# Feed-forward input weights loaded in pieces of 512 columns: 12 DMAs in place of 22

### What does this kernel compute?

```python
D_MODEL, D_FF = 1024, 2816

def reference(x, ..., w_ffn_in, w_ffn_out):
    ...
    x = x + rmsnorm(merged @ w_out[l], norm_post_mix[l])
    h2 = rmsnorm(x, norm_pre_ffn[l])
    gate, up = jnp.split(h2 @ w_ffn_in[l], 2, axis=-1)   # w_ffn_in: 1024 x 5632
    y = (jax.nn.silu(gate) * up) @ w_ffn_out[l]          # w_ffn_out: 2816 x 1024
    x = x + rmsnorm(y, norm_post_ffn[l])
    return x
```

### What does the change do?

The gate and up weights are cut into pieces of 512 columns in place of 256 (the last pair has 256), so `Wfi` comes in 12 DMAs, 10 of them twice as large. A row of a piece, the contiguous run that one packet carries, is 2 KB read and 1 KB written in place of 1 KB and 512 B. TensorE waits for a pair of pieces every fourth block in place of every second. The points at which GpSimd issues them are renumbered: 2 pieces at first (was 4), then up to 6, 9, 11 and 14 pieces (was 11, 16, 21 and 26), then the rest. The `Wfo` pieces stay as they are; 8 pieces may still be outstanding.

```diff
             wpieces = []
-            for q in range(NJB // 2):
+            NWI = -(-NJB // 4)
+            for q in range(NWI):
                 for half in range(2):
-                    c0 = half * DFF + q * 256
-                    wpieces.append((Wfi[:, :, c0:c0 + 256], w_fi_v[:, :, c0:c0 + 256]))
+                    c0 = half * DFF + q * 512
+                    c1 = min(c0 + 512, (half + 1) * DFF)
+                    wpieces.append((Wfi[:, :, c0:c1], w_fi_v[:, :, c0:c1]))
             for q in range(NJB // 2):
                 wpieces.append((Wfo[:, 2 * q:2 * q + 2, :], w_fo_v[:, 2 * q:2 * q + 2, :]))
...
-                pn = 4
+                pn = 2
...
-                                for i in range(pn, TP_AT[c] + 6):
+                                for i in range(pn, TP_AT[c] // 2 + 4):
                                     load_w(i)
-                                pn = max(pn, TP_AT[c] + 6)
+                                pn = max(pn, TP_AT[c] // 2 + 4)
...
-                        if jb % 2 == 0:
-                            weights(ti, jb)
+                        if jb % 4 == 0:
+                            weights(ti, jb // 2)
                         group(g_use(ti, jb), ...)
-                        if jb % 2 == 0:
-                            weights(ti, jb + 1)
+                        if jb % 4 == 0:
+                            weights(ti, jb // 2 + 1)
...
-                                        weights(ti, NJB + jb // 2)
+                                        weights(ti, 2 * NWI + jb // 2)
```

### What did one profiled run look like?

How to read it: one execution, slowest core, us unless ns; L and a number is a source line. 1 busy time by engine, 2 the same in 40 slices (tenths; PEclk the granted TensorE clock), 3 DMA queues, 4 the chain that set the end, 5 groups by cost and what they waited for, 6 DMA issues and landing times. The chain is left out here.

```text
span 2286.8 us, 44753 instructions; the slowest of 8 cores (2279.3 to 2286.8 us)
## 1 busy us (share of the span) xinstructions
PE 2029.9 (89%) x13600; PEld 1181.6 (52%) x13801; DVE 994.3 (43%) x2455; ACT 839.5 (37%) x1906; POOL 950.4 (42%) x1342
## 2 busy tenths in 40 slices
PE   2887759999999999999998487999999999999998
PEld 2555426666666666666666232444444444444443
DVE  4788656666666665666663121121212121212111
ACT  3777434444544454444443121121213131212111
POOL 3888675556565556555565331202020202020202
PEclk7899879999999999999999788999999999999999
DMA  7555321111111111111111499302021211111101
GB/s 211 159 173 152 110 63 40 58 58 57 58 58 50 57 59 58 44 38 40 37 39 60 101 181 157 102 19 92 19 78 34 77 35 66 46 65 47 56 19 56
DMA packets 77544, 167.51 MB, mean 73 GB/s; under 512 B 8192, under 2 KB 36352, under 8 KB 77184
## 3 DMA queue, kind: packets, MB, share of 16 engines
q1 hardware_dynamic: 51440, 147.32, 20.2%
q0 software_dynamic: 25872, 17.30, 5.9%
HBM read 148.35 MB, written 33.55 MB: 80 GB/s over the span
## 5 line engine op out<-in xcount | busy, mean ns | idle before, releaser
L1780 PE MATMUL PS<-f_h2T,f_Wfi 128*128 128x512 bf16 x2755 | 611.3, 380 | 4.9 <-ACT f_h2T L1840 1.8
L1780 PEld LDWEIGHTS PS<-f_h2T,f_Wfi 128*128 128x128 bf16 x2816 | 274.4, 98 | 328.7 <-issue 4.9
L287 PE MATMUL PS<-hT,Wi 128*128 128x256 bf16 (+1 forms) x2816 | 352.7, 279 | 0.5 <-DVE Wi L992 0.5
L1823 PE MATMUL PS<-f_Wfo,f_actT 128*128 128x512 bf16 x1380 | 310.2, 383 | 20.9 <-DMA f_Wfo<-w_fo 19.5
L1894 DVE TENSOR_TENSOR f_actT<-f_sg,PS 128x512 bf16<-128x512 bf16 x176 | 120.9, 687 | 450.3 <-PE PS L1780 413.1
L287 PE MATMUL PS<-Wi,hT 128*128 128x512 bf16 (+2 forms) x1707 | 285.1, 307 | 30.6 <-ACT hT L753 16.2
L287 PEld LDWEIGHTS PS<-hT,Wi 128*128 128x128 bf16 x2816 | 277.6, 100 | 62.3 <-issue 8.1
L1857 ACT ACTIVATE f_sg<-PS 128x512 bf16<-128x512 f32 x176 | 104.4, 597 | 364.5 <-PE PS L1780 364.0
L1823 PEld LDWEIGHTS PS<-f_Wfo,f_actT 128*128 128x128 bf16 x1408 | 138.4, 98 | 191.4 <-issue 28.7
L287 PEld LDWEIGHTS PS<-Wi,hT 128*128 128x128 bf16 x1800 | 142.6, 100 | 142.2 <-issue 45.5
L1905 DVE SCALAR_TENSOR_TENSOR f_r<-PS,f_yst,f_gains 128x512 f32<-128x512 f32 x64 | 45.1, 746 | 309.9 <-POOL f_yst L1745 309.9
(11 more groups left out here) (169 smaller groups left out, 2969.7 us busy)
## 6 DMA issues: line engine op xcount, KB each, us to landing
xb<-xp SPq DMA_DIRECT2D x32, 512.0 KB, 3.9
xb<-xm SPq DMA_DIRECT2D x32, 512.0 KB, 4.2
xr<-xm SPq DMA_DIRECT2D x32, 512.0 KB, 4.3
out<-xr SPq DMA_DIRECT2D x32, 512.0 KB, 2.9
f_xh<-out SPq DMA_DIRECT2D x32, 512.0 KB, 5.2
f_xr<-out SPq DMA_DIRECT2D x32, 512.0 KB, 3.7
out<-f_xr SPq DMA_DIRECT2D x32, 512.0 KB, 2.6
f_Wfi<-w_fi POOLq DMA_DIRECT2D x22, 512.0 KB, 25.3
```

The source lines that it names most:

```text
L287: ins = e.matmul(out_ap, lhsT=l, rhs=r, start=(i == 0), stop=(i == n - 1))
L1780: ins = e.matmul(RING[u % NR], lhsT=l, rhs=r, start=(i == 0), stop=(i == n - 1))
L1823: ins = e.matmul(RING[u % NR], lhsT=actT[:, jb, c * 128:(c + 1) * 128], rhs=Wfo[:, jb, nh * 512:(nh + 1) * 512], start=(jb == 0), stop=(jb ...
```

### What were the times without the change?

| | us |
|---|---|
| median of 3 runs | 2285.7 |
| lowest run | 2283.07 |
| the profiled execution's own time | 2288.3 |
| its span, slowest core (core 4) | 2286.8 |
| spans of all cores | 2279.3 to 2286.8 |
| TensorE busy (matmuls) | 2029.9 (89%) |
| GpSimd busy | 950.4 (42%) |

### What was expected?

The last weight's landing in the first feed-forward tile, behind a saturated weight queue, was taken as the bound. Saving 0.46 us in each of 20 units gave 9 us, of which 8 were counted: 2277 us forecast, range 2269 to 2285.

### Faster or slower?

About level: a run takes 0.26% less time than it did.

| | before | after |
|---|---|---|
| median, us | 2285.8 (8 runs) | 2279.2 (8 runs) |
| ratio, 95% interval | | 0.9974 (0.9962 to 0.9986) |
| span of the profiled execution, us | 2286.8 | 2276.8 |
| packets of the converting queue | 25,872 | 15,472 |

The ratio stands for 6 us, 3 to 9 with its interval. In some executions the cores of one die, or of both, showed a lower granted clock and took up to 13% longer; the ratios leave these executions out, and of the one profile that is of such an execution only the four cores of the other die are used.

The account below looks back on a forecast made before the run.

Parts of the forecast that it names:

- The landing of the last weight sets the end: First feed-forward tile: TensorE finishes gate and up at 1405.5 us, then takes down weights as they land, until 1433.8.
- about 5 us of matmuls: First tile's down product: the nearly 30 us up to the last weight's landing hold only about 5 us of matmul work.
- The queue is saturated, and a packet costs time of its own, 0.9 ns: Weight queue, share over 100%: 3.75 against 3.06 us per piece, the 0.69 us put down to 768 packets.
- 0.46 us less per 512 KB: Gate and up weights: 512 packets saved per 512 KB give 0.46 us, over 20 such units 9 us.
- 8 us off the last landing: First tile: of the 9 us saved in the weight queue, 8 us were taken off the last weight's landing.
- The first four units may not count: First four 512 KB units of gate and up weights: they load before the tile starts, so their saving may not count.
- The issue gates hold, and larger pairs stall TensorE harmlessly: 24 units issued by GpSimd's last scale, queue near the 22nd; TensorE may wait a few us, with over 10 us to spare.
- The rival, a rate set by bytes, ending at 2292 us: Weight queue: bytes set the rate, nothing gained; larger pairs stall TensorE early, delaying later issues; near 2292 us, no separate chance.

### Why was the prediction right, and what it sized a little too large?

The main cause of the gain: in the first feed-forward tile the kernel waits for its weights, and the queue that brings them needs less time for the same bytes when they come in longer rows. Rows of 1 KB in place of 512 B halve the packets of 20 of the 22 units of 512 KB in which the gate and up weights come. On one chip, on which the kernel before, the two halves of the change and the whole change were profiled, the queue took 3.61 us for 512 KB with the whole change in place of 3.98. There, with the rows widened and TensorE's waits adapted to them, but the DMAs of 512 KB, the window and the issue points of before, the stretch from the start of the feed-forward part to the last weight went from 141.6 to 134.8 us; with the whole change it was 134.4 us, and with everything but the wide rows 140.4 us (cores 0 to 3 of each). In that kernel with the new schedule and the old rows the time was 1.0010 times that of before (0.9998 to 1.0021). Whether the count of the packets or the length of a row is what counts was not separated: at the same bytes each sets the other.

- **"The landing of the last weight sets the end."** It held. Before, TensorE finished gate and up at 1405.5 us and idled 19.5 us on down weights until 1433.8. After, it began the down product a little later in its stretch (112.2 in place of 110.7 us from the start), and still ended the stretch 7.7 us sooner, and the remaining 853 us of the span did not change. With the new schedule and the old rows it began the down product 6 us later and ended the stretch no later. The "about 5 us of matmuls" in the last 28 us of before are 8.8 by TensorE's rows: while it waited its granted clock was the lower one (0.50 of the full, 1.2 GHz, from 1412 to 1434 us), and 2 matmuls took 1.01 us there in place of 0.59. That costs nothing as long as the landing sets the end.
- **"The queue is saturated, and a packet costs time of its own, 0.9 ns."** The direction held both ways: 512 fewer packets per 512 KB raised what the queue wrote in a stretch of 32 us from 4.29 to 4.72 MB, and 1,024 more, with rows of 256 B, lowered it from 4.24 to 4.34 MB on seven cores of before to 3.80 to 3.96 on six cores, beside an equal load of the other queue, and made the kernel 13 us slower (4 to 21). GpSimd was not what held the queue back: it spent 0.90 us on the issue of a piece of 512 KB, and the queue 3.9 us on bringing it. The Trainium skill, "DMA: Bandwidth & Descriptors", section "Why small descriptors are slow (HBM only)", speaks of a fixed overhead per packet on trn2. The traces agree in kind: the same bytes in fewer packets took 3.6 us in place of 4.0 per 512 KB. The Trainium skill, "DMA: Bandwidth & Descriptors", section "Specifications", has 512 B as the least transfer for line rate; here rows that write 512 B were still slower than rows that write 1 KB, and the measurement decides.
- **"0.46 us less per 512 KB."** This was the term sized too large, and the reading behind it was wrong. It came from how far apart the pieces landed, 3.75 us for gate and up (1,024 packets) and 3.06 us for down (256 packets), with the difference put down to the packets alone. What the converting queue wrote in the same two stretches of before, 1377.6 to 1400.1 us and 1400.1 to 1433.8 us of core 4, with no load of another queue beside it, is

```profile
q0 software_dynamic: 6018, 3.32, 121.4%
```

```profile
q0 software_dynamic: 2804, 5.38, 101.2%
```

  That is 3.55 and 3.28 us per 512 KB (0.524 MB times the time over the MB): several pieces are under way together, so in the first stretch more than six pieces were written and in the second less than eleven. Counted so, the two kinds lie 0.27 us apart on this core and 0.39 in the mean of the eight (3.68 us for the units 17 to 22, 3.29 for the 11 behind them), where the prediction had 0.69; 0.39 us for 768 packets would have priced 512 at 0.26. The widened rows saved somewhat more than that. By the queue's rows it was 3.91 before and 3.55 after, 0.36 us, in the first two profiles, and on the chip with the four kernels 3.98 and 3.61 (0.524 MB times 30 us over 3.95 and 4.35 MB), 0.37 us. So the price of 0.46 us came within a quarter of what was measured in part by luck: the gap was read too large, and the widened rows gave more per packet (0.7 ns) than the true gap has (0.5 ns). What makes that difference is open.
- **"8 us off the last landing."** The stretch shrank by 7.7 us between the two first profiles and by 6.6 on the one chip. The time fell by 6 us (3 to 9) to 2279.2 where 2277 was forecast; the 2 us between them are no more than the interval of the ratio.
- **"The first four units may not count."** They counted, but little. The first gate matmul came 31.0 us after the start of the part before and 31.2 after, which says nothing of the queue, as it waited for ScalarE and not for weights; before, the row is

```profile
1326.21 21.98 PE L1780 MATMUL PS<-f_h2T,f_Wfi 128*128 128x512 bf16 x94 [1.75 <-ACT f_h2T L1840]
```

  The packets of the queue, counted in units of 512 KB from the start of the part (the one chip, means of 8 cores), show where the 6.5 us between the last packets went: the first four units were written by 30.5 us before and 29.6 after; the next 16, the rest of the wide ones, took 65.9 and 60.6 us, 0.33 us less each; the 13 units behind them, whose rows are as before, 43.7 and 43.4.
- **"The issue gates hold, and larger pairs stall TensorE harmlessly."** Both held, the first by less than was thought. When GpSimd was done with its last scale it had issued 24 units; the prediction put the queue at about the 22nd, and by its packets 23.2 were written (mean of 8 cores), so less than one unit was left. The issues behind it came in time: the same kernel with every issue point two pieces earlier had the ratio 0.9972 where the change had 0.9974. TensorE's waits for gate and up weights grew from 0.1 to 1.4 us and were taken from its idle time on the down weights.
- **The rival, a rate set by bytes, ending at 2292 us**, fell with the run of the widened rows alone (0.9965 of the time before, 0.9936 to 0.9993). That fewer or larger DMAs are needed for the gain fell with the same run, in which they number 22 and bring 512 KB each. The Trainium skill, "DMA: Bandwidth & Descriptors", section "Bandwidth", advises to batch to 1 MiB or more for a high share of the peak. In this saturated queue the size of a DMA added next to nothing: with wide rows the stretch was 134.8 us by DMAs of 512 KB and 134.4 by DMAs of 1 MB. DMAs of 1 MB with narrow rows were not run. A window of 16 pieces in place of 8 gave 0.9989 (0.9962 to 1.0017), which holds no gain and one of several us alike.
- **GpSimd** was busy 6.3 us less (950.4 to 944.1) with ten instructions fewer (1,342 to 1,332); that is off the path, since the kernel with 22 issues and wide rows kept the gain.

Two readings lead astray. The first profiles differ by 10.0 us, 2.7 of it a mixer that ended sooner on the slowest core. And TensorE's busy time rose from 2029.9 to 2047.8 us, because the first trace lacks records: 13,600 matmuls against 13,801.

### What carries over to other kernels?

Where TensorE's idle rows in one stretch all name a weight load, and the queue's share there is at or over 100%, look at packets and bytes of that queue, and try the same bytes in longer contiguous rows; here they landed sooner, by 22 DMAs as by 12. Take the price from the bytes that the queue wrote in a window and not from the gaps between landings of transfers that are under way together. Then price the gain for the transfers between the point from which the queue does not run empty and the last landing, and expect waits for coarser pieces to be free as long as they are taken from idle time at the end. A difference of a few us in one stretch is to be compared on the same chip and between marks of the same stretch.

### What did the runs show of the hardware?

- **One kernel's stretch differed between two chips by more than half of this effect.** The kernel with the new schedule and the old rows needed 136.7 us from the start of the feed-forward part to the last weight on one chip and 140.8 on another (one profile each, means of 8 cores); the median of the kernel before was 2286.3 us on the first and 2290.3 on the second. Compared across chips the schedule seemed to gain 2.9 us; on one chip it gained 0.4.
- **The share of a queue is not elapsed time.** The converting queue's packets took 5.9% of 16 engines' span before and 5.3% after, 135 and 121 us per engine: 14 us less, where the last landing came 7.7 us sooner. In the saturated stretch the share is 113.5% before and 106.6% after, so the times of packets overlap, and the bytes landed in a window are the better measure.
- **No sharp fall when the rows halve again.** Rows of 256 B cost 13 us (4 to 21), where 15 had been worked out from the count of packets alone.
- **Landings that are under way together do not show the rate of their kind.** By the gaps between landings, pieces with rows of 512 B and of 2 KB took 3.75 and 3.06 us (core 4 of before); by the bytes that the queue wrote, 3.68 and 3.29 (mean of 8 cores).
